# Retention heads in one layer of a hybrid backbone: the last state's products ahead of the heads' sums, masks two heads ahead

**Profiler page.** How to read it: one execution, slowest core, us unless ns; L and a number is a source line. 1 busy time by engine, 2 the same in 40 slices (tenths; PEclk the granted TensorE clock), 3 DMA queues, 4 the chain that set the end, 5 groups by cost and what they waited for, 6 DMA issues and landing times. The chain is left out here.

```text
span 1496.8 us, 25891 instructions; the slowest of 8 cores (1454.5 to 1496.8 us)
## 1 busy us (share of the span) xinstructions
PE 1294.2 (86%) x10616; PEld 900.3 (60%) x10616; DVE 865.7 (58%) x1901; ACT 287.6 (19%) x555; POOL 482.3 (32%) x509
## 2 busy tenths in 40 slices
PE   6689999998797527888878888999998989899997
PEld 4679999996687526888778787343332323333332
DVE  2576721556588786778635156474747475656442
ACT  4210121122376722222220221020000000000000
POOL 0400000000000023676300024556555655566651
PEclk8589999997699759999997777899999989999999
DMA  9735420120443200000025359999999998999994
GB/s 296 217 111 175 169 67 29 58 77 22 138 139 124 72 0 3 4 4 4 3 82 184 91 164 301 298 307 310 327 303 320 310 320 284 318 318 327 328 320 153
DMA packets 74741, 264.82 MB, mean 177 GB/s; under 512 B 12296, under 2 KB 14920, under 8 KB 70656
## 3 DMA queue, kind: packets, MB, share of 16 engines
q0 software_dynamic: 53264, 202.40, 42.2%
q1 hardware_dynamic: 20352, 60.48, 12.7%
q10 hardware_dynamic: 1008, 0.30, 0.2%
HBM read 261.92 MB, written 1.23 MB: 176 GB/s over the span
## 5 line engine op out<-in xcount | busy, mean ns | idle before, releaser
L2325 DVE SCALAR_TENSOR_TENSOR pe_p<-pe_u,pe_xb 128x1024 f32<-128x1024 f32 (+1 forms) x176 | 214.8, 1220 | 245.4 <-issue 190.9
L2134 PE MATMUL pe_acc<-pe_v,pe_ws 128*32 128x512 f32 (+2 forms) x704 | 341.6, 614 | 2.6 <-DVE pe_summed L2344 2.6
L2037 POOL DMA_INDIRECT pe_u<-in_peer_u,pe_idxT x176 | 174.1, 989 | 233.2 <-DVE pe_p L2325 113.3
L2037 POOL DMA_INDIRECT pe_v<-in_peer_v,pe_idxT x176 | 164.6, 935 | 70.4 <-issue 41.5
L2134 PEld LDWEIGHTS pe_acc<-pe_v,pe_ws 128*32 128x32 f32 (+2 forms) x704 | 62.8, 108 | 187.0 <-issue 186.6
L2103 PE MATMUL pe_xb<-pe_x_hi,pe_one 86*128 86x512 f32 x352 | 162.8, 462 | 3.7 <-DVE pe_x_lo L2375 2.8
L2103 PEld LDWEIGHTS pe_xb<-pe_x_hi,pe_one 86*128 86x128 f32 x352 | 69.3, 197 | 150.1 <-DVE pe_p L2325 76.2
L2104 PE MATMUL pe_xb<-pe_x_lo,pe_one 86*128 86x512 f32 x352 | 144.6, 411 | 0.0
L1544 POOL TENSOR_TENSOR rw_bg<-rw_rw_state,rw_ig 128x256 f32<-128x256 f32 x14 | 8.7, 622 | 371.9 <-DVE rw_kg L1583 370.9
L143 PE MATMUL wp_ps<-h_hi,wp_wh 128*128 128x372 f32 (+1 forms) x216 | 75.5, 350 | 11.8 <-DVE wp_wl L358 6.7
L998 PE MATMUL nf_ps<-h_own,nf_w 128*128 128x194 f32 x336 | 66.8, 362 | 11.8 <-ACT narrow L963 11.8
(11 more groups left out here) (432 smaller groups left out, 2475.9 us busy)
## 6 DMA issues: line engine op xcount, KB each, us to landing
md_w<-in_ada_w POOLq DMA_DIRECT2D x17, 1024.0 KB, 7.1
nf_w<-in_w_narrow SPq DMA_DIRECT2D x21, 512.0 KB, 3.6
ps_w<-in_peer_wq SPq DMA_DIRECT2D x16, 512.0 KB, 5.9
raw<-in_w_qkv SPq DMA_DIRECT2D x6, 1024.0 KB, 6.1
wp_w<-in_w_wide SPq DMA_DIRECT2D x9, 512.0 KB
wide<-in_xT SPq DMA_DIRECT2D x8, 559.0 KB
md_lent<-in_ada_w SPq DMA_DIRECT2D x4, 1024.0 KB
mg_wb<-in_w_br SPq DMA_DIRECT2D x8, 512.0 KB, 4.9
```

Source lines behind the costliest of these rows:

```text
L2037: pool.indirect_dma_start(out=to[0:rows(n)], out_offset=None, in_=table, in_offset=bass.IndirectOffsetOnAxis(ap=idxT[0:rows(n), n:n + 1], ...
L2134: mm = MM(acc[b * BATCH:b * BATCH + size(b), at], wsel[group_of[m] % 2][0:rows(m), i, 0:size(b)], vb[m % NV][0:rows(m), at], start=(k % ST ...
L2325: V.scalar_tensor_tensor(prod[n % 2][0:r], ub[n % NU][0:r], 1.0, xb[n % 2][0:r], ALU.mult, ALU.mult, accum_out=dots[0:r, n:n + 1]).then_in ...
```

**Timings so far.**

| | us |
|---|---|
| median of 3 runs | 1515.6 |
| lowest and highest | 1508.2, 1574.6 |
| the profiled execution | 1498.6 |
| its span, slowest core (core 3) | 1496.8 |
| spans of the 8 cores | 1454.5 to 1496.8 |
| mean granted TensorE clock, core 3 | 0.902 |

**Task.**

```
def step(R, xs):
    qi, ki, vi = xs
    scores = jnp.einsum('bhid,bhjd->bhij', qi, ki) * decay_in
    o = (jnp.einsum('bhij,bhjv->bhiv', scores, vi)
         + jnp.einsum('bhid,bhdv->bhiv', qi, R) * cross_decay[None, :, :, None])
    R = (R * chunk_decay[None, :, None, None]
         + jnp.einsum('bhjd,bhjv->bhdv', ki * state_decay[None, :, :, None], vi))
    return R, o
```

**Modification.** TensorE's list now has the scores of heads 0 and 1, then the products of the last state, then the sums; ahead of the sums of heads 1 to 6 stand the scores of the next head each. VectorE goes from the scaled queries straight into its loop. There it makes the mask of head h + 2 behind the product of head h, for the first six heads. The wait for its own product (pm_s) ahead of a mask is gone, as the mask no longer goes into the buffer that this product reads. The edges of narrow are masked behind the product of head 2. ScalarE's exponentials keep their order.

```
-    LAST_AT = 4
...
-             ("turn", 3), ("narrow", 3), ("score", 0)]
+             ("turn", 3), ("narrow", 3), ("score", 0), ("score", 1), ("last", 0)]
     for h in range(H):
-        order += [("score", h + 1)] * (h + 1 < H) + [("sum", h)] + [("last", 0)] * (h == LAST_AT)
+        order += [("score", h + 1)] * (1 <= h < H - 1) + [("sum", h)]
...
                 ins.then_inc(qs_s, 1)
-                for h in range(2, 4):
-                    mask_of(h)
-                dve.wait_ge(copied, EARLY)
-                v = narrow[:, 0:PAIRS, 0:OWN_W:OWN_W - 1]
-                TT(v, v, om[:].unsqueeze(1).broadcast_to([P, PAIRS, 2]), ALU.mult).then_inc(masked_s, 1)
                 for h in range(H):
...
-                    if h + 4 < H:
-                        dve.wait_ge(pm_s, h + 1)
-                        mask_of(h + 4)
+                    if h == 2:
+                        dve.wait_ge(copied, EARLY)
+                        v = narrow[:, 0:PAIRS, 0:OWN_W:OWN_W - 1]
+                        TT(v, v, om[:].unsqueeze(1).broadcast_to([P, PAIRS, 2]), ALU.mult).then_inc(masked_s, 1)
+                    if h + 2 < H:
+                        mask_of(h + 2)
```

**Outcome.** Run time went down by 0.9%.

The changed kernel takes 1486.1 us in the median of 42 runs (1461.9 to 1569.1), the kernel before 1502.1 in the median of 42 (1476.0 to 1574.6). In some executions of either kernel the cores of one die, or of both, run at a lower granted clock and take some per cent longer; the ratio without them is **0.991, with a 95% interval of 0.987 to 0.994**: 14 us less, between 9 and 19. The forecast was 16.9 less, to 1498.7 from the three runs then at hand.

The account below looks back on a forecast made before the run. The retention loop was taken as bound by TensorE and its half clock. The 38.20 us become 3.65 (products) + 17.66 (heads) = 21.31, so 16.9 us off the 1515.6 median gives 1498.7 us, range 1487 to 1514.

Parts of the forecast that it names:

- The gap and the products: TensorE's idle stretch after the first two heads' scores: 32 records of the last state's products fill it in 3.65 us.
- The stage's range, 15.5 to 17.3: Retention stage: expected 16.9 us shorter, with bounds from the products' price and from VectorE being late.
- The loop at full clock: Retention heads after the products: at clock 1.00 a head costs 2.40 us, the whole loop 17.66 us.
- The price of a late VectorE: Retention loop: VectorE late by 0.2 us in each of seven heads would cost 1.4 us.
- cover of the masks: Retention loop: VectorE's product and mask take 2.05 us of a 2.40 us head, leaving 0.35 us slack.
- A: Retention loop: the clock holds at 1.00; 16.9 us less, median 1498.7 us; chance 0.70.
- Rival B: Retention loop: clock falls midway and stays down; 5.1 us less if one head in, median 1510.5 us; chance 0.17.
- C: Start of the gap: products don't start at once, clock falls; end 1.2 us later, median 1516.8 us; chance 0.04.
- D: Later stages: one waits for something that doesn't move, so the gain is lost; 0 to 5 us, 1513; chance 0.09.
- The limit of 0.81: Skill's die limit, 13/16 clock with dense matmuls on three or more cores; in the loop, gain would be 11.9 us.

Follow-up runs that it names:

- e1: Kernel before with only the TensorE and ScalarE list changed, VectorE's order kept; ratio to before 0.984 (0.972 to 0.997), 3 of 8 cores at half clock.
- e3: Kernel before with the last state's products made twice, in the gap and behind head 4; median 1485.3 us against 1503.6 before.
- e2: Kernel before with only VectorE's order changed, masks two heads ahead; median 1498.0 us against 1503.6 before.
- e6: Changed kernel with each head's scores right ahead of its own sum; ratio to before 1.008 (1.000 to 1.017), 40.6 to 42.6 us in the stage.
- e5: Changed kernel run once more on eight more cores, nothing altered; ratio to before 0.995 (0.984 to 1.006), 22.3 us in the stage.
- e7: Changed kernel with heads taken in pairs, scores side by side, two more buffers; ratio to before 0.989 (0.982 to 0.997), 19.9 us in the stage.
- e8: e7 with the edge-state products in a pair's sums also side by side; ratio to before 0.989 (0.980 to 0.997), 16.1 us in the stage.
- e9: Same kernel as e8 with more runs; ratio to before 0.978 (0.969 to 0.986), 16.1 us in the stage.
- e4: Kernel before with the last state's products behind the sum of head 7 instead of head 4; ratio to before 1.012 (1.002 to 1.022).

**Why the prediction was right, and where it wasn't.**

**What bounds the stage.** Right: TensorE's clock. It is shown by e1's two cores, one program at two clocks, and by e3, with more work in less time.

**The gap and the products.** 3.65 us were expected for the 32 records and 3.70 measured; 16.4 us of stage on the mean against 16.9, and 16.8 on core 3, whose times the sum was made from. On the other cores TensorE had worked at 0.50 for less time than on core 3 before the change (23.9 to 26.6 us against 26.7), as their clocks fell earlier in the pause or, on core 0, behind it; the sum from one core didn't see that. The stage's range, 15.5 to 17.3, was said to hold the bounds above but left one out: products at 6.61 us would have made it 13.9. As they took 3.70, nothing came of it.

**The loop at full clock.** 17.66 us expected, 17.68 measured, with TensorE never waiting. VectorE's slack came out as 0.40 us a head against the 0.35 worked out.

**The price of a late VectorE: wrong.** The prediction said that the cover of the masks was 0.35 us a head and that VectorE being late by 0.2 us in each of seven heads would cost 1.4 us. That priced a pause of TensorE at its own length. That step failed. The runs put another number in its place: one pause of 0.6 us cost 9.5 to 12.9 us on 5 of 16 cores (e1, e3), one of 0.8 us cost 9.5 us on 1 of 8 (e2), and one in each head 18 us and more, the pauses themselves among it, on 8 of 8 (e6). So the poor end of the stage was not 1.4 us away. The forecast stands because the cover of 0.35 us held on every core; e6 shows what was at stake, as 0.8 us of waiting in each head gave back the whole gain. The prediction's ground for A, that the clock fell only where TensorE had been idle, was read from core 3; on core 0 of before the first sum starts at 354.08 and the clock falls at 354.59, with TensorE busy again.

**Rival B** had its price nearly right and its reason incomplete. It was argued from the heads' inability to raise the clock; a fall at 357, one head in, was to give 33.1 us from the end of the scores to TensorE's end, and the three cores of e1 took 34.7 to 34.9 on that count. But in these runs the fall came only behind a pause; without one it came on none of 24 cores (the changed kernel, e5, e7). The rule of the Trainium skill (TensorE: Matmul & The Clock Gate, the section on psum-queue depth-cycling) that short idles between groups of matmuls that cycle through PSUM cost the clock is borne out by e6, with 0.8 us of idle a head; what was seen is one fall that lasts and no swing. It didn't apply to the changed kernel, whose scores run a head ahead, so that its loop has no such idles.

**C and D.** The products started at once, so C didn't arise. For D: the stage is 16.4 us shorter and the time 14, with an interval of 9 to 19, so no loss further on is shown and a small one is not excluded. The limit of 0.81 did not appear in the loop. It did in other stages, on cores 2 and 3 in the execution after: two cores of a die, where the Trainium skill (TensorE: Matmul & The Clock Gate, Part 1) speaks of the whole die, and the other two stayed at 1.00.

**Still open:** why the same pause costs the clock on some cores and not on others, why the first pause of e8 and e9, 0.60 us, cost it on none of 16, and how long a pause these heads can bear.

**What to carry to other kernels.**

Where TensorE waits for a first result, put matmuls there that are due anyway, and then see that the loop behind has no pause: in a loop like this one, what a pause can cost isn't its length but the clock for the rest of the loop. Look in the profile for stretches with TensorE at 100% and the clock at 0.50; in this stage each of them began in a pause of TensorE or at most 2.7 us behind one. And ask of small matmuls in a row whether neighbours use different rows or write different columns; here that took the loop from 17.7 to 11.5 us (16.1 less the 0.9 of the first scores and the 3.7 of the products), together with two more buffers and VectorE's work in pairs.

**What the runs showed of the hardware.**

- The eight heads, one at a time, kept TensorE busy without a gap for some 32 us and the clock stayed at 0.50 (e4, all cores). It rose 3.7 to 6.7 us after the products of the last state began, behind head 4 (before, e2, e3) as behind head 7 (e4).
- The same heads held the full clock for 17.7 us (changed kernel, 16 of 16 cores). What held the clock here did not raise it.
- Behind one pause of 0.6 or 0.8 us the clock fell 2.5 to 2.7 us later, in the middle of busy work, on the six cores that lost it (e1, e2, e3), so the fall need not stand where its cause is.
- With two heads side by side, a pause of 0.60 us cost the clock on none of 16 cores (e8, e9); the one of 0.92 us came too near the end of the loop to tell.
- Two float32 matmuls on the same 96 rows that write different 64 columns ran side by side: eight records in 0.88 us (e8), four in 0.86 (changed kernel).
